# Weight chunks of an encoder block: which load writes the scratch copy, and when the store of it is issued

## The diff under test

Three things are changed. The transposed input is laid out on the host as [tile, partition, 8, 512], so that one partition's half tile is one contiguous piece. The plan of the copies is another: most chunks of the second half of FFN 1, of the input and output projections and of FFN 2 get one or more further float32 loads before the copy is made, and 24 chunks of FFN 2 (`CONV`) are no longer stored from on-chip memory: GpSimd's queue copies them from `w_tiles` to `wscr` with a cast, memory to memory, 8 of them during the attention of tile 1 and 16 during that of tile 2. And SyncE stores a chunk one chunk later, and the first chunk's store after the transposed input of tile 1 has landed.

```diff
-    xT_d = din("xT", [D, S])
+    xT_d = din("xT", [NT, 128, 8, T])
...
         if CAT["f", 0] + 24 <= c < CAT["f", 0] + 48:
+            return (1, 2, 3, 2, 3, 2, 3, 2)[c % 8]
+        if c >= CAT["f", 1]:
+            return (1, 2, 3, 2, 2, 3)[(c - CAT["f", 1]) % 6]
+        if CAT["in"] <= c < CAT["out"]:
             return 1 + c % 2
-        if c >= CAT["f", 1]:
-            return (1, 2, 2, 3)[(c - CAT["f", 1]) % 4]
-        return 1
+        return 2 if CAT["out"] <= c < CAT["out"] + 4 else 1
+
+    CONV = [[CAT["f", 1] + n for n in range(48) if n % 6 in kinds] for kinds in ((0,), (1, 4))]
...
-            if uses[c] == float_uses(c):
+            if uses[c] == float_uses(c) and c not in CONV[0] and c not in CONV[1]:
...
+    def wait_scratch(eng, m):
+        c = seq[m][0]
+        for g in range(2):
+            if c in CONV[g]:
+                eng.wait_ge(s_conv[g], 16 * len(CONV[g]))
+        if c in KEPT_AT:
+            wait_stored(eng, KEPT_AT[c])
...
+        def convert(g, n):
+            pool.dma_start(out=scr[CONV[g][n]], in_=wtl_d[CONV[g][n]]).then_inc(s_conv[g], 16)
...
-                               in_=xT_d[512 * hf:512 * hf + 512, i * T:(i + 1) * T].rearrange("(d p) t -> p d t", p=128)
+                               in_=xT_d[i][:, 4 * hf:4 * hf + 4, :]
...
+            if ph == "A" and i in (1, 2) and t % 12 == 4 and t // 12 < len(CONV[i - 1]):
+                convert(i - 1, t // 12)
...
         def store(m):
             if 0 <= m < NSEQ and kept[m]:
                 wait_landed(sp, m)
+                if m == 0:
+                    sp.wait_ge(s_x0[1][1], 16)
...
-                wait_stored(sp, KEPT_AT[seq[m][0]])
+                wait_scratch(sp, m)
...
-            store(m - 2)
+            store(m - 3)
```

More of the change, by code:

```diff
@@ L149, in build_program @@
     s_lamc = sem("s_lamc")
+    s_conv = [sem("s_conv%d" % k) for k in range(2)]
     s_scr = [sem("s_scr%d" % k) for k in range(NSLOT)]
@@ L1586 @@
         m["x"] = xs[b]
-        m["xT"] = np.ascontiguousarray(xs[b].T)
+        m["xT"] = np.ascontiguousarray(xs[b].reshape(NT, T, 8, 128).transpose(0, 3, 2, 1))
         in_maps.append(m)
```

## The computation

```python
D_MODEL, BATCH, SEQ, D_FF = 1024, 8, 4096, 4096
x = layer_norm(ALPHA * x + 0.5 * swiglu(x, ffn1_gate, ffn1_up, ffn1_down))   # (silu(x@g) * (x@u)) @ d
z = x @ w_in                                  # q, k, v, LRU input, LRU gate, forget gate
fox = forgetting_attention(q, k, v, fg)       # 8 heads of 64, causal, decay from cumsum(log sigmoid(fg))
rec = rg_lru(causal_depthwise_conv(lx))       # gated linear recurrence along the sequence
mix = concat([fox, gelu(lg) * rec]) @ w_out
x = layer_norm(ALPHA * x + mix)
x = layer_norm(ALPHA * x + 0.5 * swiglu(x, ffn2_gate, ffn2_up, ffn2_down))
```

## Baseline

| what | before |
|---|---|
| time, three runs | 3813.27, 4440.82 (median), 4465.75 us |
| profiled execution, its own time | 3844.51 us |
| span of it (core 6, the slowest; the others 3793.1 to 3842.9) | 3842.9 us |
| TensorE matmul busy | 3678.9 us, 96% of the span |
| mean granted TensorE clock, cores 0, 1, 4, 5 / 2, 3, 6, 7 | 0.992 / 0.982 to 0.985 |
| float32 weight loads (`ws<-w_tiles`) | 170, median 10.8 us from issue to landing |
| scratch loads (`ws<-wscr`) | 686, median 3.6 us |
| scratch stores (`wscr<-ws`) | 110, median 8.5 us |
| loads of the transposed input (`xTs<-xT`) | 16, median 14.2 us |
| DMA share, core 6, at 0 to 96 / 288 to 384 / 576 to 672 / 960 to 1057 / 2883 to 3843 us | 0.90 / 0.97 / 1.02 / 1.01 / 0.36 |
| granted clock, core 6, at 1057 to 1153 / 1153 to 1249 us | 0.89 / 0.81 |

### Its profile

How to read it: one execution, slowest core, us unless ns; L and a number is a source line. 1 busy time by engine, 2 the same in 40 slices (tenths; PEclk the granted TensorE clock), 3 DMA queues, 4 the chain that set the end, 5 groups by cost and what they waited for, 6 DMA issues and landing times.

```text
span 3842.9 us, 55434 instructions; the slowest of 8 cores (3793.1 to 3842.9 us)
## 1 busy us (share of the span) xinstructions
PE 3678.9 (96%) x18131; PEld 1533.3 (40%) x18492; DVE 1620.2 (42%) x2312; ACT 1434.0 (37%) x2246; POOL 292.3 (8%) x482
## 2 busy tenths in 40 slices
PE   7998898999999999999999999999999999999998
PEld 3443343444433344333443344433344333432343
DVE  2234744435452354534445254442445423423454
ACT  1014432223222332343324443255432555666410
POOL 1012111001110000000000000000000000000000
PEclk9999999999988999999999999999999999999999
DMA  8799799646975357643445344542345422322354
GB/s 188 177 192 219 187 178 187 183 132 166 216 172 159 115 163 191 173 148 119 161 150 180 102 130 155 163 154 94 116 160 162 150 88 94 116 77 77 105 168 144
DMA packets 165280, 577.53 MB, mean 150 GB/s; under 512 B 18832, under 2 KB 27024, under 8 KB 165008
## 3 DMA queue, kind: packets, MB, share of 16 engines
q1 hardware_dynamic: 132080, 476.43, 37.7%
q0 software_dynamic: 32928, 97.53, 16.5%
HBM read 596.96 MB, written 74.45 MB: 175 GB/s over the span
## 4 chain that ended last, share of the span: by engine, by line
PE 83%; DMA 7%; issue 4%; DVE 3%; ACT 2%; POOL 1%; DVEq 0%; POOLq 0%; ACTq 0%; SPq 0%
PE pbig L607 41%; PE pbig L633 18%; PE pbig L772 5%; PE pbig L525 5%; PE pbig L507 4%; DMA ws<-w_tiles 3%; PE pbig L528 3%; PE pbig L652 3%; PE pbig L667 1%; DMA ws<-wscr 1%; ACT xTs L808 1%; PE pbig L739 1%; DMA wscr<-ws 1%; DMA xTs<-xT 1%; PE pbig L704 1%
## 5 line engine op out<-in xcount | busy, mean ns | idle before, releaser
L607 PE MATMUL pbig<-xTs,ws 128*128 128x512 bf16 x7483 | 1738.3, 384 | 28.5 <-issue 10.2
L607 PEld LDWEIGHTS pbig<-xTs,ws 128*128 128x128 bf16 x7680 | 721.7, 98 | 998.8 <-issue 229.9
L808 ACT ACTIVATE xTs<-pbig,biasT 128x512 bf16<-128x512 f32 (+3 forms) x1152 | 686.7, 648 | 610.1 <-PE pbig L507 609.4
L633 PE MATMUL pbig<-ws,hT 128*128 128x512 bf16 x3743 | 871.0, 384 | 39.3 <-DMA ws<-w_tiles 25.4
L1088 DVE SCALAR_TENSOR_TENSOR sg<-sg,pbig 128x512 f32<-128x512 f32 x480 | 329.4, 686 | 938.5 <-ACT sg L866 938.4
L866 ACT ACTIVATE sg<-pbig 128x512 f32<-128x512 f32 x480 | 286.4, 597 | 1036.8 <-PE pbig L607 1033.8
L633 PEld LDWEIGHTS pbig<-ws,hT 128*128 128x128 bf16 x3840 | 362.9, 98 | 519.7 <-issue 130.6
L1093 DVE TENSOR_TENSOR hT<-sg,pbig 128x512 bf16<-128x512 f32 x480 | 329.3, 686 | 331.3 <-PE pbig L607 323.2
L1107 DVE SCALAR_TENSOR_TENSOR xres<-pbig,xres 128x512 f32<-128x512 f32 x240 | 161.9, 681 | 444.6 <-PE pbig L633 443.9
L507 PE MATMUL pbig<-qT,kT 64*128 64x512 bf16 (+3 forms) x1152 | 216.8, 371 | 29.3 <-ACT xTs L808 20.1
L772 PE MATMUL pbig<-xTs,ws 128*128 128x512 bf16 x993 | 226.2, 379 | 6.2 <-DMA ws<-w_tiles 4.4
(11 more groups left out here) (123 smaller groups left out, 1788.4 us busy)
## 6 DMA issues: line engine op xcount, KB each, us to landing
ws<-wscr SPq DMA_DIRECT2D x686, 512.0 KB, 3.6
ws<-w_tiles POOLq DMA_DIRECT2D x170, 512.0 KB, 10.8
wscr<-ws SPq DMA_DIRECT2D x110, 512.0 KB, 8.5
xres<-x SPq DMA_DIRECT2D x8, 2048.0 KB, 11.7
out<-xres SPq DMA_DIRECT2D x32, 512.0 KB, 6.5
lnp<-ln_g SPq DMA_DIRECT2D x24, 512.0 KB, 6.2
lnp<-ln_b SPq DMA_DIRECT2D x24, 512.0 KB, 7.1
xTs<-xT POOLq DMA_DIRECT2D x16, 512.0 KB, 14.2
```

Source lines behind the costliest of these rows:

```text
L607: ins = pe.matmul(bank(b), lhsT=ws[:, sl, dc * 256 + (fc % 2) * 128:dc * 256 + (fc % 2 + 1) * 128], rhs=xT[:, par, dc, :], start=dc == 0, ...
L633: ins = pe.matmul(bank(b), lhsT=hT[:, fc, tc * 128:(tc + 1) * 128], rhs=ws[:, sl, fcl * 512:(fcl + 1) * 512], start=fc == 0, stop=fc == 15)
L808: act.activation(out=Pt(i)[:, w % 2, e, c0:T], in_=bank(4 + e)[:, c0:T], func=AF.Exp, scale=0.125, bias=biasT[:, j, 2 * c + e:2 * c + e + ...
```

## A guess before measuring

TensorE bounds the kernel, its matmuls filling 96% of the span; only its 55.7 us idle for DMA can be won. 18 + 4 + 3 = 25 us off 3813 us gives 3790 us, range 3750 to 3830.

## On the chip

Run time stayed within half a per cent, down by 0.48%.

The changed kernel takes 3797.66 us (median of five runs, 3794.79 to 3798.55); the kernel before, run beside it, 3813.27 to 3820.41 us. The ratio is 0.9952, with a 95% interval of 0.9941 to 0.9964: 18 us less (0.0048 x 3820). A mean over dies, where one is given, takes the latest core of each die whose four cores all had a mean granted clock of 0.989 or more.

What follows compares the result with a forecast made beforehand.

Steps and rivals of the forecast that it cites:

- The start: Start of the kernel: a contiguous transposed input may give back half of TensorE's 8.1 us wait for it, 4 us.
- The full stretches: First two FFN 2: fewer stores lower the DMA share from 1.0 to about 0.9, saving 18 of 25.4 us waiting.
- Storing later: SyncE's stores: its 682.0 us of waiting before loads is mostly off the path; storing later removes perhaps 3 us.
- The way to a slower kernel: Conversions and added float32 loads hold up loads behind them on their queue, 145 us largely on TensorE: 3900 us; chance 0.05.
- The clock: Behind a full stretch, where core 6 had 0.81 to 0.89 for 190 us: a little gain, no size given.

## Afterwards

### Why the prediction was right

Forecast: 3790 us, within 2%, by 25 us of waits for DMA saved (3813 less 25 is 3788, rounded). Measured: 3797.66 us and a ratio of 0.9952 (0.9941 to 0.9964), 18 us less. The reason given, that only TensorE's idle time for DMA can be won, held. The terms of the sum did not come out one by one: in the traces the start gave 13 us (forecast 4), the waits for weight chunks behind it 21 (forecast 18), storing each chunk one chunk later nothing that can be seen (forecast 3), and a cost of 20 us that the forecast had left to its slower outcome came on top. That the sum came so near is in part luck, since the errors nearly cancel.

**Main cause.** TensorE waits less for its input and its weight chunks, because of the input's layout and of the new plan of the copies (which use of a chunk writes the scratch copy, with 24 chunks converted from float32 to bf16 memory to memory). In the traces the last of the cores to begin its 2944th of 18,492 matmuls, at some 650 us, does so 26 us earlier than before; the second FFN 2 adds 7 us, and 20 us are given back, in two stretches, to conversions that meet other transfers. This leaves 14 us; the timed executions have 18. The traced execution of before is 3 to 14 us quicker than the mean of its timed ones, so the leads may be larger than these. Each part was tried: the layout alone measured 0.996 (0.9932 to 0.9989), the plan alone 0.9981 (0.9952 to 1.0009), both without the new store order 0.9947 (0.9897 to 0.9997), the whole change 0.9952, and the store order alone 0.9997 (0.9983 to 1.0012). Taken over all dies (cores 0 to 3 or 4 to 7) at full clock, the latest core needs 3817.8 us before, 3805.2 with the layout alone and 3807.8 with the plan alone, with standard errors of 1.0 to 1.5.

**The start, put at 4 us, was 13 on the core that counts.** The forecast took half of the 8.1 us that core 6 waited for the transposed input. With the contiguous input that wait is 1.7 us on the slowest core, the waits for chunk loads around it are shorter too (16.4 to 13.8 us), and the cores no longer start unevenly: 512 matmuls had begun after 132.8 to 144.2 us before and 129.1 to 131.2 us after. With the layout alone this was 131.5 to 132.5 us, and the mean over dies was 12.6 us less. Its one trace has the lead gone by the 1536th matmul (359.8 to 363.8 us, before 354.4 to 365.9); whether this is more than the quickness of the one traced execution of before stays open.

**The full stretches, put at 18 us, gave about that, but not where it was worked out.** The forecast took stores out of the first two FFN 2. The DMA share there fell from 1.02 and 1.01 to 0.89 and 0.92 (forecast: about 0.9), and TensorE's wait for float32 chunks in the down projections from 25.4 to 7.0 us on the slowest core (on the other cores from 10.2 to 20.4 us down to 1.9 to 8.8). Of the lead of 21 us, however, 10 were won earlier, where the second half of the first FFN stores 3 chunks instead of 12: from the 512th to the 1536th matmul a core takes 220.3 to 224.9 us before and 210.4 to 212.7 in every kernel with the new plan. The forecast had no term for that stretch; that the stores are what counts in it was not tried by itself.

**Storing later, put at 3 us, shows no gain.** That SyncE's 682 us of waiting in front of its loads is off TensorE's path was right: undoing only this part put 252 us of it back (619.6 against 367.5 us), and the ratio to the kernel before was 0.9947, with it 0.9952. A gain or loss of 3 us lies within the noise of either. TensorE's wait for scratch loads rose all the same, from 5.8 to 13.3 us. That belongs to the conversions: with these issued elsewhere it is 0 to 4.3 us on the four cores at full clock.

**The way to a slower kernel did happen, in small.** The forecast named conversions that hold up loads behind them on their own queue. They held up another queue's: a scratch load whose median is 3.9 us took 22.45 us, while three conversions and four output stores fell together, and TensorE waited 8.82 us for it. SyncE also waited for those stores, for 16.5 us, but it had issued that load before. The trace has in 16 us with conversions 172 packets of SyncE's queue, and 1562 in 16 us without. The Trainium skill, page "DMA: Bandwidth & Descriptors", section "Queues, rings and completion order", says that a DMA engine takes turns between the queues packet by packet, a whole packet from one before the next; the trace agrees as far as it goes, since in those 16 us a conversion's packet of 32,768 bytes held an engine for 3.75 us and a 4,096-byte packet of SyncE's queue for 0.24 us, but no row shows the turns themselves. With the conversions issued away from the stores and the load of x the kernel took 3781.11 and 3781.81 us, ratio 0.9882 (0.984 to 0.9925), and the two stretches of 128 matmuls in which the changed kernel needs 31.3 to 37.6 and 32.0 to 34.6 us were back at 26.0 and 25.7. Conversions by themselves are not harmless: five of them within 13 us, away from everything large, still made TensorE wait 2.8 and 4.3 us for a scratch load on two of four cores.

**The clock gave nothing of its own.** The forecast counted a little for a granted clock of 0.81 to 0.89 over 190 us. In that one execution of before four cores had some 160 us at 0.81: cores 6 and 7 from 1117 us on, but cores 2 and 3 from 3635, far behind the full stretches. The timed runs of before at 3813 to 3820 us lie 24 to 31 us under its 3844.51 us, and the gain is measured against them. The clock did add to each long wait: in the changed kernel it was 0.50 (1.2 GHz) from 716.6 to 726.8 us on core 7, around the end of the 8.82 us wait, and the 12 matmuls behind that wait took 5.28 us where 12 before it took 2.76.

### What to carry to other kernels

Compare two traces only after asking how each stands among the timed executions of its kernel: the trace of before was 14 us quicker than the executions beside the run with the new layout alone, and by it the layout seemed to be worth nothing, where those executions have 12.6 us. Look for stores in every stretch where the DMA engines are full, not only in the fullest: 10 of the 21 us that the plan won in the traces came from one that the forecast had passed over. A queue's long waits are worth nothing by their length; ask what TensorE waits for, and undo that one line to see. Copies from memory to memory that nobody waits for still take the engines from the loads that somebody does: put them where no large store or load is under way and not many at once, and compare when the late load was issued with when it landed, to tell a late issue from a slow transfer.

### What the runs showed of the hardware

Conversions from float32 to bf16 within device memory take 9.4 us at the median from issue to landing, not much more than a chunk load of the same size with a cast (8.8), and yet they leave SyncE's queue a ninth of its packets: 172 in 16 us beside them, 1562 after them. A conversion of 512 KB of bf16 moves in 16 packets of 32,768 bytes, which took 3.75 us each in that stretch; a scratch load moves in packets of 4,096 bytes, which took 0.24 us there. The same half tiles of input, 512 KB of bf16 each, cost the first matmuls less when each partition's piece is contiguous: in the first 40 us the casting queue handled 2883 packets before (4.92 MB) and 1429 after (5.23 MB).
